# Attention scores of a hybrid decoder layer as 64-row products, the two maps side by side into two banks

## The edit

The padded copies, their VectorE instructions and their buffers go. A score product takes its 64 rows of K and of the queries (AM) directly. The first map of unit n and the second map of unit n-1 are issued alternately; they lie in different rows of the array and go to different banks. So the scores of unit n-1 are complete one unit later than before, except at the end of a chunk, where both maps of the last unit follow each other. A new semaphore s_half separates the first map's products of a unit from the second map's products in the same bank. The scheduler's numbers and dependencies follow.

```diff
+def closes_pair(n):
+    return n + 1 == NU or UNITS[n + 1][0] != UNITS[n][0]
+
+def scored_by(n):
+    return n if closes_pair(n) else n + 1
...
-        P.add("DVE", ("qp", i), 0.35, 0.4, [("qev", p, h // 2), ("places", 0)] + ([("S", last[i - NQP])] if i >= NQP else []))
...
-        P.add("PE", ("S", n), 0.45 if is_diag(n) else 0.25, 1, [("qp", i)] +
+        us = 0.15 + (0.13 if closes_pair(n) else 0.0)
+        if is_diag(n) if closes_pair(n) else (n and is_diag(n - 1) and not closes_pair(n - 1)):
+            us += 0.25
+        P.add("PE", ("S", n), us, 1, [("qev", p, h // 2)] +
               [("kev", b // 4, h) for b in key_blocks(n)] +
               ([("ex", n - NS)] if n >= NS else []) + ([("S", n - 1)] if n else []))
...
-        P.add("ACT", ("ex", n), us, 0.5, [("S", n)] + ([("PV", n - NPT)] if n >= NPT else []) +
+        P.add("ACT", ("ex", n), us, 0.5, [("S", scored_by(n))] + ([("PV", n - NPT)] if n >= NPT else []) +
...
+            def map_scores(n, m):
+                p, h, u = UNITS[n]
+                rows = slice(64 * m, 64 * m + 64)
+                for x, kb in enumerate(key_blocks(n)):
+                    c0 = (2 * x + m) * 128 if u == 0 else m * 256 + x * 128
+                    q0 = p * 256 + (128 if u == 0 else x * 128)
+                    yield e.matmul(S[n % NS][:, c0:c0 + 128],
+                                   lhsT=K[rows, kb // 4, h, kb % 4 * 128:(kb % 4 + 1) * 128],
+                                   rhs=AM[rows, h, q0:q0 + 128], start=(m == 0 and x == 0),
+                                   stop=(m == 1 and x == 1 and not is_diag(n)))
+
+            def scored(n, ins):
+                if is_diag(n):
+                    ins = e.matmul(S[n % NS][:], lhsT=ident, rhs=negm.unsqueeze(1).to_broadcast([128, 4, 128]),
+                                   start=False, stop=True)
+                ins.then_inc(s_s, 1)
+
             def scores(n):
                 p, h, u = UNITS[n]
-                w.wait_ge(s_qp, count["qp", i])
+                w.wait_ge(s_qev, count["qev", p, h // 2])
                 if n >= NS:
                     w.wait_ge(s_ex, n - NS + 1)
-                for x, kb in enumerate(key_blocks(n)):
+                for kb in key_blocks(n):
                     w.wait_ge(s_kev, count["kev", kb // 4, h])
-                    kT = K[:, kb // 4, h, kb % 4 * 128:(kb % 4 + 1) * 128]
-                    for m in range(2):
-                        if u == 0:
-                            q0, c0 = m * 256 + 128, (2 * x + m) * 128
-                        else:
-                            q0 = c0 = m * 256 + x * 128
-                        ins = e.matmul(B[:, c0:c0 + 128], lhsT=kT, rhs=Qp[:, q0:q0 + 128],
-                                       start=(x == 0 and m == 0), stop=(x == 1 and m == 1 and not is_diag(n)))
-                if is_diag(n):
-                    ins = e.matmul(B[:], lhsT=ident, rhs=negm.unsqueeze(1).to_broadcast([128, 4, 128]), start=False,
-                                   stop=True)
-                ins.then_inc(s_s, 1)
+                if n and not closes_pair(n - 1):
+                    w.wait_ge(s_half, n)
+                    for one, ins in zip(map_scores(n, 0), map_scores(n - 1, 1)):
+                        pass
+                    one.then_inc(s_half, 1)
+                    scored(n - 1, ins)
+                else:
+                    for one in map_scores(n, 0):
+                        pass
+                    one.then_inc(s_half, 1)
+                if closes_pair(n):
+                    w.wait_ge(s_half, n + 1)
+                    for ins in map_scores(n, 1):
+                        pass
+                    scored(n, ins)
...
-            def pair_queries(i):
-                p, h = ph(i)
-                w.wait_ge(s_qev, count["qev", p, h // 2])
-                w.wait_ge(s_cpool, 2)
-                if i >= NQP:
-                    w.wait_ge(s_s, last[i - NQP] + 1)
-                q = AM[:, h, p * 256:(p + 1) * 256]
-                e.tensor_copy(out=QP[i % NQP][0:64, 0:256], in_=q[0:64, :])
-                e.tensor_copy(out=QP[i % NQP][64:128, 256:512], in_=q[64:128, :]).then_inc(s_qp, 1)
```

More of the change, by code:

```diff
@@ L26 @@
 NPC = 58 + 256
-NS, NPT, NQP, NF, NR = 3, 6, 3, 3, 3
+NS, NPT, NF, NR = 3, 6, 3, 3
 SCRATCH = 4096
@@ L280, in make_plan @@
         group(("tp", i), 0.15, 2, [("ab", i)])
-        P.add("DVE", ("te", i), 0.45, 0, [fin(("tp", i)), ("qp", i)], give=("tp", i))
+        P.add("DVE", ("te", i), 0.45, 0, [fin(("tp", i))], give=("tp", i))
     for n, (p, h, u) in enumerate(UNITS):
         i = 4 * p + h
-        P.add("PE", ("S", n), 0.45 if is_diag(n) else 0.25, 1, [("qp", i)] +
+        us = 0.15 + (0.13 if closes_pair(n) else 0.0)
+        if is_diag(n) if closes_pair(n) else (n and is_diag(n - 1) and not closes_pair(n - 1)):
+            us += 0.25
+        P.add("PE", ("S", n), us, 1, [("qev", p, h // 2)] +
               [("kev", b // 4, h) for b in key_blocks(n)] +
@@ L448, in build_program @@
         PT = [sb(f"PT{i}", [128, 512], BF) for i in range(NPT)]
-        QP = [sb(f"QP{i}", [128, 512], BF) for i in range(NQP)]
         JK = sb("JK", [128, 2, 128])
@@ L509, in build_program @@
         d_xr = [sem(f"d_xr{i}") for i in range(4)]
-        s_f, s_sta, s_s, s_pv = sem("s_f"), sem("s_sta"), sem("s_s"), sem("s_pv")
+        s_f, s_sta, s_s, s_pv, s_half = sem("s_f"), sem("s_sta"), sem("s_s"), sem("s_pv"), sem("s_half")
         s_wca, s_sq, s_rb, s_vea, s_tz, s_ae, s_sg, s_ex, s_sx, s_upa, s_mrb, s_cact = (sem(n) for n in (
@@ L518, in build_program @@
             "s_car"))
-        s_qp, s_o, s_t2, s_ab, s_te, s_woe, s_upr, s_dne, s_mms, s_md4, s_y, s_dstep, s_cdve = (sem(n) for n in (
-            "s_qp", "s_o", "s_t2", "s_ab", "s_te", "s_woe", "s_upr", "s_dne", "s_mms", "s_md4", "s_y", "s_dstep",
+        s_o, s_t2, s_ab, s_te, s_woe, s_upr, s_dne, s_mms, s_md4, s_y, s_dstep, s_cdve = (sem(n) for n in (
+            "s_o", "s_t2", "s_ab", "s_te", "s_woe", "s_upr", "s_dne", "s_mms", "s_md4", "s_y", "s_dstep",
             "s_cdve"))
@@ L690, in scores @@
+            def scored(n, ins):
[3 more added lines that the diff above has]
+                ins.then_inc(s_s, 1)
             def scores(n):
                 p, h, u = UNITS[n]
-                i = 4 * p + h
-                B = S[n % NS]
-                Qp = QP[i % NQP]
-                w.wait_ge(s_qp, count["qp", i])
+                w.wait_ge(s_qev, count["qev", p, h // 2])
@@ L721, in values @@
                     w.wait_ge(s_vea if v_on_act(kb // 4) else s_ved, count["vev", kb // 4, kb % 4])
-                w.wait_ge(s_cpool, 4 if u >= 15 else 3)
+                w.wait_ge(s_cpool, 3 if u >= 15 else 2)
                 for m in range(2):
@@ L1150, in dve_program @@
                     carry(*a)
-                elif kind == "qp":
-                    pair_queries(*a)
                 elif kind == "t1":
@@ L1190, in places @@
             def places():
-                for i in range(NQP):
-                    ins = e.memset(QP[i][:], 0.0)
-                ins.then_inc(s_cpool, 1)
                 w.wait_ge(d_const, 64)
```

## The computation

```python
h = rmsnorm(x, norm_mix_g)                        # x: (4, 4096, 1024) float32
q, k, v, lru_u, lru_g = split(h @ w_in)           # 512 columns each
# q, k: (B, S, H=4, 2 maps, 64); v: (B, S, H=4, 128)
s = einsum('bhiqd,bhikd->bhiqk', q * 64**-0.5, k) # i: the two maps
s = where(dist >= 0, s - slopes * dist, -inf)     # causal, ALiBi
p = softmax(s)
p = p[:, :, 0] - lam * p[:, :, 1]
o = rmsnorm(einsum('bhqk,bhkd->bhqd', p, v), subln_g) * (1 - lambda_init)
lru = rg_lru(causal_conv(lru_u)) * gelu(lru_g)
x = x + concat(o, lru) @ w_out
x = x + square(relu(rmsnorm(x) @ w_up)) @ w_down
return rmsnorm(x, final_g)
```

## The kernel as it stood

| | before |
|---|---|
| device time, median of 3 | 1170.57 us (1170.48 to 1174.27) |
| profiled execution | 1171.39 us, span 1169.2 us |
| TensorE busy, share of the span | 1058.7 us, 91% |
| ScalarE busy | 619.7 us, 53% |
| VectorE busy | 613.2 us, 52% |
| GpSimd busy | 234.4 us, 20% |
| chain that ended last, by engine | PE 79%, issue 7%, DVE 6%, ACT 5%, DMA 2% |
| mean granted TensorE clock, cores | 0.970 to 0.976 |

### Profiler output for the unedited kernel

The page is one execution under the profiler, slowest core; times in us unless marked ns, Lnnn a source line. Parts: engine busy times, 40 slices in busy tenths (PEclk is TensorE's granted clock), DMA queues, the critical chain, the costliest instruction groups (busy, mean ns, idle before and its releaser), DMA issues.

```text
span 1169.2 us, 24280 instructions; the slowest of 8 cores (1162.6 to 1169.4 us)
## 1 busy us (share of the span) xinstructions
PE 1058.7 (91%) x8515; PEld 636.7 (54%) x8640; DVE 613.2 (52%) x1231; ACT 619.7 (53%) x924; POOL 234.4 (20%) x254
## 2 busy tenths in 40 slices
PE   0779798889999999999699999999999899999994
PEld 0355556666768768777577544444444344444441
DVE  1278869787756754657522434343447243433435
ACT  1355958879898998988989321211222221211221
POOL 2122525434123240232421200000003200000000
PEclk9799899989999999999899999999999899999997
DMA  9702020202020020000850755444446634444403
GB/s 235 215 1 38 2 37 1 38 2 38 2 38 3 2 38 2 2 2 2 133 157 2 190 84 84 76 73 73 73 73 141 148 57 83 77 73 73 72 2 143
DMA packets 9621, 75.51 MB, mean 65 GB/s; under 512 B 1184, under 2 KB 1568, under 8 KB 1696
## 3 DMA queue, kind: packets, MB, share of 16 engines
q0 software_dynamic: 6480, 46.40, 24.6%
q1 hardware_dynamic: 3024, 27.56, 6.7%
HBM read 111.97 MB, written 8.39 MB: 103 GB/s over the span
## 4 chain that ended last, share of the span: by engine, by line
PE 79%; issue 7%; DVE 6%; ACT 5%; DMA 2%; POOL 1%; DVEq 0%; ACTq 0%; SPq 0%; another core or an unknown queue 0%; POOLq 0%
PE F L603 51%; PE O L727 11%; PE S L706 9%; PE F L651 4%; DMA X<-xb 2%; PE F L596 1%; ACT PT L814 1%; PE F L630 1%; DVE UC L984 1%; DVE RI L1007 1%; PE F L657 1%; DVE OC L1036 1%; ACT L799 1%; PE F L626 0%; ACT SQ L761 0%
## 5 line engine op out<-in xcount | busy, mean ns | idle before, releaser
L814 ACT ACTIVATE PT<-S,BT 128x512 bf16<-128x512 f32 x512 | 321.4, 699 | 40.6 <-PE S L706 36.9
L727 PE MATMUL O<-V,PT 128*128 128x129 bf16 x2176 | 213.4, 222 | 27.2 <-ACT PT L814 14.2
L706 PE MATMUL S<-QP,K 128*128 128x128 bf16 x2176 | 212.0, 221 | 4.5 <-DVE QP L1022 1.9
L727 PEld LDWEIGHTS O<-V,PT 128*128 128x128 bf16 x2176 | 149.5, 98 | 73.8 <-issue 48.3
L850 ACT ACTIVATE AM<-R 128x512 bf16<-128x512 f32 x64 | 40.1, 629 | 238.1 <-DVE R L1088 204.5
L1088 DVE SCALAR_TENSOR_TENSOR R<-F,RBM 128x512 f32<-128x512 f32 x128 | 88.4, 691 | 136.2 <-PE F L603 135.9
L603 PE MATMUL F<-X,WIN 128*128 128x512 bf16 x476 | 125.8, 394 | 35.4 <-DMA X<-xb 27.8
L706 PEld LDWEIGHTS S<-QP,K 128*128 128x128 bf16 x2176 | 147.2, 99 | 18.9 <-issue 9.0
L603 PE MATMUL F<-AM,WS 128*128 128x512 bf16 x622 | 150.7, 379 | 1.9 <-DVE X L1096 0.3
L603 PE MATMUL F<-LM,WS 128*128 128x512 bf16 x620 | 151.3, 379 | 1.1
L603 PE MATMUL F<-V,WS 128*128 128x512 bf16 x503 | 111.8, 382 | 0.6 <-issue 0.2
(11 more groups left out here) (113 smaller groups left out, 1169.4 us busy)
## 6 DMA issues: line engine op xcount, KB each, us to landing
WS<-wml POOLq DMA_DIRECT2D x36, 1024.0 KB, 13.9
X<-xb POOLq DMA_DIRECT2D x8, 1024.0 KB, 8.8
K<-win SPq DMA_DIRECT2D x2, 2048.0 KB, 23.1
X<-xo SPq DMA_DIRECT2D x2, 2048.0 KB, 12.4
K<-xo SPq DMA_DIRECT2D x2, 2048.0 KB, 12.2
yT<-X SPq DMA_DIRECT2D x4, 1024.0 KB, 9.0
yT<-K SPq DMA_DIRECT2D x4, 1024.0 KB, 4.0
V<-win SPq DMA_DIRECT2D x1, 2048.0 KB, 24.2
```

What stands on the lines that cost most here:

```text
L706: ins = e.matmul(B[:, c0:c0 + 128], lhsT=kT, rhs=Qp[:, q0:q0 + 128], start=(x == 0 and m == 0), stop=(x == 1 and m == 1 and not is_diag(n)))
L727: ins = e.matmul(O[:, m, o0:o0 + 129], lhsT=Pt[:, p0:p0 + 128], rhs=V[:, kb, h, :], start=(u == 0 and x == 0), stop=(x == 1 and is_diag(n)))
L814: ins = e.activation(out=Pt[:], in_=B[:], func=AF.Exp, bias=BT[:, col:col + 1], scale=0.125)
```

## Expected

TensorE's queue was taken to set the pace, with ScalarE close behind allowing at most 90 us. 1170.6 - 22 (overlap gain left after the half-unit wait) + 10 (ScalarE's waits) gave about 1158 us, range 1125 to 1215.

## Measured

New time over old: 1.0434, so slower.

The changed kernel takes 1222.59 us (median of four runs, two sets; 1170.81 us before in the same sets): 4.3% more, ratio 1.0434 with a 95% interval of 1.041 to 1.0459. The difference is 51.8 us. The 1284.5 us further down is the undisturbed one of two executions of its kernel: in the other, the cores of one die ran at a mean granted clock of 0.79 instead of 0.95, and it took 1466 us.

A forecast was written before the change was run, and what follows sets the result against it.

The forecast's parts named there:

- 1170.6 - 22 + 10: Whole kernel: time before, less the gain left after the half-unit wait, plus ScalarE's added waiting; about 1158 us.
- TensorE's queue sets the pace: From 62 to 647 us TensorE is busy 542.6 of 585 us, ScalarE 494.5; ScalarE allows at most 90 us gain.
- the halves run side by side: Attention scores: a unit's four products take about 0.11 us instead of 0.22; 544 units, 60 us less.
- weight loads would not forbid the overlap: Score products: one-column products with their weight loads go at 25 ns each, so loads allow the halves to overlap.
- The wait for the first half of the unit before: Every attention unit: next scores start 0.35 us after the last instead of 0.28 with one PV between; 22 us gain left.
- The shorter lead of ScalarE: Maps finish one unit later, leaving ScalarE one exp in hand instead of two during a projection half; adds 10 us.
- The drain that would turn the result round: Rival: switching 128-row and 64-row products drains the array, 0.16 us twice a unit; about 1280 us; slower in all 0.36.
- The 1195 us for neither drain nor overlap: Case in attention: no drain but no overlap either, so the waits alone give about 1195 us; no chance of its own.

## Afterwards

### Why the prediction was wrong

The forecast was 1158 us, with a range to 1215; the kernel took 1222.6, on the other side and outside the range. The main cause of the outcome is the step between 128-row and 64-row products in TensorE's queue. Each group of 64-row score products stands between 128-row value products or projections, and each border costs about 0.1 us in which no product starts: value products to scores went from 0.22 to 0.33 us, and scores to what follows stayed at 0.22 although the products fill only 0.11. That this is the shape, and nothing else in the change, was shown in three ways. With the changed order and waits but products over 128 rows the kernel took 1185.2 us, 37 less. With the old kernel and its old order, and scores narrowed to 64 rows, it took 1250.6, 79 more than before. And with attention untouched and one product in eight of the MLP narrowed it took 52.5 us more, 0.205 us for each of 256 narrow products, two borders each.

The sum that the runs give, in us: both shapes in one queue +99 (both maps in the same 64 rows, so that nothing overlaps, 1284.5, against 128 rows in the same order, 1185.2); overlap of the halves -62 (1284.5 against 1222.6); half-unit wait +8 and later completion of a map with the order it brings +5.5 (128 rows in the changed order, with and without this wait: 1185.2 and 1176.7, which is 13.4 and 5.5 above the kernel before on the same chips). That makes +51, and +52 was measured. The terms are differences between whole kernels in a chain, so they add up nearly by construction and hold each other's interplay; what tests them is the spacing in order of time and the MLP kernel.

The step of the prediction that failed is its sum: 1170.6 - 22 + 10 had no term for the border between the shapes. It knew the border only as a rival, and so put it at nothing. The runs showed 0.2 us for each visit to the 64-row shape, more than the 0.11 us that the overlap gives back.

Point by point:

- That TensorE's queue sets the pace: right. From 300 to 500 us it is 192.2 of 200 us busy after the change too, and ScalarE falls from 182.6 to 157.4 us.
- That the halves run side by side and save 0.11 us a unit, 60 us in all: right. The four products start within 0.06 us of each other. Without the overlap a unit takes 0.66 us instead of 0.55, and the kernel 62 us more, of which about 20 us can be the lower clock (below).
- That weight loads would not forbid the overlap, from one-column products with their loads at 25 ns each: held, the four loads of the scores take 0.11 us from the first start to the last end. But those products are all of the full height, so their spacing says what a load costs among its like, and nothing about the border. There the load is not made ahead: it starts with the product, at 401.35 and 401.57 us in the profile after.
- The wait for the first half of the unit before, put at 0.07 us where only values lie between, with 22 of the 60 us left to gain: it exists, and its size was too large. It should have cost 38 us by the forecast, and cost 8 where it was taken out alone. That was with 128-row products, whose units last longer and leave more time for it. With 64-row products nothing of it is seen, because the border is longer: behind a projection half, where the wait is long over, scores start 0.96 to 0.97 us after it, 0.1 more than the 0.86 to 0.87 that other work needs, the same excess as behind values. The changed kernel itself without this wait was not tried, since products of different rows may then meet in one bank.
- The shorter lead of ScalarE, put at 10 us: 5.5 by the runs, together with the order that it brings. ScalarE's wait for scores grew from 36.9 to 128.2 us, and to 96.4 in the run where the whole cost is 5.5 us. It is a large number on an engine with slack.
- The drain that would turn the result round stood there as the strongest way to the other side, at 0.16 us a border and 1280 us in all. It is the cause; the size was wrong by 60%, at 0.1 us a border. Part of the 0.16 us passes while the products before the border are still recorded as running: scores start 0.06 us before the recorded end of the last value product. With 0.1 a border the same sum would have been 1170.6 + 544 x (0.2 - 0.11) = 1220 us. That this meets 1222.6 is partly luck: it leaves out the 13 us of the wait and the order, and the spacing of 64-row products in the old order says 114 us where 79 reached the end. The failure was of weight: a queue that crosses the border about a thousand times (544 units, in and out) was given, with every other way to be slower, 0.36.
- The 1195 us for neither drain nor overlap was given without its working. 128-row products in the changed order are that case, and took 1185.2 us.

The Trainium skill (TensorEngine Tiling (Array Packing), Key Properties) states that changing the tiling mode drains TensorE. These runs agree in that each change costs time, 0.1 us; by the recorded ends, which are modelled, the array is not quite empty when the next product starts.

The clock takes a part that can be estimated. The mean granted clock of the cores fell from 0.974 to 0.959. In the profile after, from 540 to 550 us, TensorE is 3.11 of 10 us busy (it waits 6.8 us for ScalarE, which runs a square root and a gelu over long tiles) and the clock stands at 0.50, 1.2 GHz; before, the same happened from 570 to 580 us, with 5.40 us busy.

Before (first row) and after (second), busy time by ten us, PE first, then PEld, DVE, ACT, POOL, clock, DMA share, GB/s:

```profile
570.00:580.00 10.00, 5.40 (x48) 5.15 (x49) 5.86 (x5) 8.57 (x12) 6.77 (x4) 0.50 1.00 153
```

```profile
540.00:550.00 10.00, 3.11 (x28) 1.80 (x28) 3.76 (x2) 8.72 (x10) 5.19 (x4) 0.50 1.00 156
```

The border is there at this level too. From 510 to 520 us after the change, also at 0.50, scores start 0.53 us after values; before, from 575 to 580 us, eight value products fill 0.87 us, so four take about 0.43:

```profile
511.08 0.59 PE L758 MATMUL O<-V,PT 128*128 128x129 bf16 x4
511.61 0.40 PE L708 MATMUL S<-AM,K 64*128 64x128 bf16 x4
```

An estimate of its part: on the slowest core, TensorE's busy time times (1 - clock), added up over windows of 2 us, is 20.5 us before, 34.2 after, 25.3 with 128 rows in the changed order and 53.5 with both maps in the same rows. By this about 14 of the 52 us can be the clock, 9 of the 37 between 128 and 64 rows, 28 of the 99, and 19 of the 62. It is an estimate of what the lower level costs TensorE, not of what reaches the end, and no run separates it. The price of a border doesn't rest on it: it is read from stretches at 1.00, and in the MLP test, where the clock was as before (0.970 to 0.979), it was the same.

### What to carry to other kernels

Two 64-row products side by side do save time, but count the borders first: here each cost 0.1 us and a pair of borders 0.2, while two pairs of overlapped 128-column products gave back 0.11, so a 64-row group would have to save twice as much between two borders before it gains. Row-tiled products that stay among themselves would cross no border; no run here tried that. Padding to the full height keeps the queue in one shape, and the zeros cost TensorE nothing here (221 ns a product of 128 rows, 223 of 64). A cost per product measured among equals says nothing about a queue that alternates.

### What the runs showed of the hardware

- A change between 128-row and 64-row products costs 0.10 to 0.11 us on the way in and as much on the way out, for 128-column products (0.33 us between groups instead of 0.22 to 0.23). For single 512-column products in the MLP, without any semaphore, both ways together cost 0.205 us. The weight load of the first product behind the border is not made ahead: it starts 0.00 to 0.01 us before its product, and 0.05 to 0.06 us before it where the shape stays.
- Products in rows 0 to 63 and 64 to 127 that write to different banks do run side by side: four of 128 columns start within 0.06 us instead of 0.17.
- A product of 64 rows takes as long as one of 128: 223 ns against 221 in the old order.
- A wait of TensorE on its own product of the unit before, mostly with other products between, cost 8 us over 544 units, about 15 ns each, with 128-row products.
